# A decoder-layer kernel: which engine resets the semaphores at the end of a block

### Which function is being tuned?

```python
def _layer(x, c, q_pos, past, P, rel):
    mod = jnp.einsum('bd,de->be', jax.nn.silu(c), P['w_ada']) + P['b_ada']
    sh1, sc1, gt1, sh2, sc2, gt2 = [m[:, None, :] for m in jnp.split(mod, 6, axis=-1)]
    h = _rms(x, P['norm_g'][0]) * (1.0 + sc1) + sh1
    qkv_pre, z, b, a, q_nsa, kv_nsa, g_nsa, g_merge = _split(h @ P['w_in'], IN_SIZES)
    ...
    o_a, conv_new, s_new = _deltanet(qkv_pre, z, b, a, conv_buf, s0, P['conv_w'], P['a_log'],
                                     P['dt_bias'], P['onorm_g'])
    ...
    o_b, win_new = _nsa(q_nsa.reshape(B, T, NSA_KV, NSA_G, NSA_DH), g_nsa, kv_nsa, q_pos, nsa_past,
                        P['cmp_pe'], P['cmp_w1'], P['cmp_w2'], rel)
    gate_a, gate_b = jnp.split(jax.nn.sigmoid(g_merge), 2, axis=-1)
    mixed = (gate_a * (o_a @ P['w_oa']) + gate_b * (o_b @ P['w_ob'])) @ P['w_out']
    x = x + gt1 * _rms(mixed, P['norm_g'][1])
    h = _rms(x, P['norm_g'][2]) * (1.0 + sc2) + sh2
    gate, up = jnp.split(h @ P['w_gu'], 2, axis=-1)
    x = x + gt2 * _rms((jax.nn.silu(gate) * up) @ P['w_down'], P['norm_g'][3])
    return x, ...
```

### What does the change do?

Both instructions of the reset, the clear and the increment by START, are issued by GpSimd and no longer by SyncE. Their number, their place behind the barrier and the queue of free semaphores stay as they are.

```diff
     def __exit__(self, *e):
         done = self.ctx.__exit__(*e)
 
         for s in self.sems:
-            self.nc.sync.sem_clear(s)
-            self.nc.sync.sem_inc(s, START)
+            self.nc.gpsimd.sem_clear(s)
+            self.nc.gpsimd.sem_inc(s, START)
             self.pool.idle.append(s)
         return done
```

### Where does the old version spend its time?

The page is one execution under the profiler, slowest core; times in us unless marked ns, Lnnn a source line. Parts: engine busy times, 40 slices in busy tenths (PEclk is TensorE's granted clock), DMA queues, the critical chain, the costliest instruction groups (busy, mean ns, idle before and its releaser), DMA issues. The chain is left out here.

```text
span 1834.5 us, 28998 instructions
## 1 busy us (share of the span) xinstructions
PE 1650.4 (90%) x11733; PEld 1458.3 (79%) x11733; DVE 745.0 (41%) x1290; ACT 556.1 (30%) x899; POOL 177.7 (10%) x177
## 2 busy tenths in 40 slices
PE   3999999999999979969699899889985999997996
PEld 2599999999999979748554454459984999997995
DVE  1145545545545521434243343344536333332223
ACT  3243433433433421100023233242333333331222
POOL 0003223223223210300000000000000000000000
PEclk9899999999999986878779899999997999998997
DMA  6432132132132215269233343452212233333211
GB/s 181 129 93 72 45 104 72 45 104 71 46 104 75 76 35 156 75 175 290 69 95 113 117 135 115 133 190 92 91 66 74 76 90 89 91 90 95 95 63 46
DMA packets 232975, 182.17 MB, mean 99 GB/s; under 512 B 8726, under 2 KB 225295, under 8 KB 232681
## 3 DMA queue, kind: packets, MB, share of 16 engines
q1 hardware_dynamic: 211146, 164.97, 29.9%
q10 hardware_dynamic: 21728, 15.82, 2.9%
HBM read 166.31 MB, written 23.02 MB: 103 GB/s over the span
## 5 line engine op out<-in xcount | busy, mean ns | idle before, releaser
L723 PE MATMUL dn_pg<-proj_xh,dn_wh 128*128 128x260 f32 x960 | 200.7, 290 | 6.6 <-DVE dn_wl L1034 6.1
L723 PE MATMUL dn_pg<-proj_xh,dn_wl 128*128 128x260 f32 x960 | 199.5, 289 | 0.0
L723 PE MATMUL dn_pg<-proj_xl,dn_wh 128*128 128x260 f32 x960 | 198.3, 288 | 0.0
L251 PE MATMUL gu_ps<-fh_xh,gu_wh 128*128 128x260 f32 x704 | 142.9, 284 | 19.1 <-DVE gu_wl L320 19.1
L723 PEld LDWEIGHTS dn_pg<-proj_xh,dn_wh 128*128 128x128 f32 x960 | 148.4, 190 | 8.1 <-DVE dn_wl L1034 7.5
L723 PEld LDWEIGHTS dn_pg<-proj_xh,dn_wl 128*128 128x128 f32 x960 | 148.7, 190 | 0.0
L723 PEld LDWEIGHTS dn_pg<-proj_xl,dn_wh 128*128 128x128 f32 x960 | 148.5, 190 | 0.0
L251 PE MATMUL gu_ps<-fh_xh,gu_wl 128*128 128x260 f32 x704 | 142.8, 285 | 0.0
L251 PE MATMUL gu_ps<-fh_xl,gu_wh 128*128 128x260 f32 x704 | 142.7, 285 | 0.0
L251 PEld LDWEIGHTS gu_ps<-fh_xh,gu_wh 128*128 128x128 f32 x704 | 109.7, 190 | 19.5 <-issue 19.5
L251 PEld LDWEIGHTS gu_ps<-fh_xh,gu_wl 128*128 128x128 f32 x704 | 109.6, 190 | 0.0
(11 more groups left out here) (477 smaller groups left out, 3261.6 us busy)
## 6 DMA issues: line engine op xcount, KB each, us to landing
all_ring<-in_w_gu SPq DMA_DIRECT2D x44, 512.0 KB, 5.1
all_ring<-in_w_in SPq DMA_DIRECT2D x32, 512.0 KB, 6.5
att_ada<-in_w_ada SPq DMA_DIRECT2D x16, 1024.0 KB, 5.4
dn_xs<-in_w_in SPq DMA_DIRECT2D x24, 512.0 KB, 3.8
fd_ring<-in_w_down SPq DMA_DIRECT2D x8, 1408.0 KB, 6.2
fr_ada<-in_w_ada SPq DMA_DIRECT2D x8, 1024.0 KB, 8.7
all_ring<-in_cache_sel_kv SPq DMA_DIRECT2D x64, 128.0 KB, 2.2
all_ring<-in_cache_win_kv SPq DMA_DIRECT2D x16, 512.0 KB, 6.5
```

The lines of the kernel that those rows point to most:

```text
L251: last = pe.matmul(self.ps[:, j, c, 0:HALF], w[:, j, k, :], x[:, k0 + k, c * HALF:(c + 1) * HALF], start=(k0 + k == 0 and w is self.wh and ...
L723: last = pe.matmul(pg[:, j, c, 0:HALF], w[:, j, k, :], x[:, k, c * HALF:(c + 1) * HALF], start=(k == 0 and term == 0), stop=(k == KD - 1 a ...
```

### What were the times without the change?

| what | before |
| --- | --- |
| median of 3 runs | 1833.33 us |
| the profiled execution | 1835.8 us, its span 1834.5 us |
| TensorE matmul (PE) | 1650.4 us busy, 90% |
| weight load (PEld) | 1458.3 us, 79% |
| VectorE (DVE) | 745.0 us, 41% |
| ScalarE (ACT) | 556.1 us, 30% |
| GpSimd (POOL) | 177.7 us, 10% |
| mean granted TensorE clock | 0.93 of full speed |
| DMA | 182.17 MB, mean 99 GB/s |

### What was predicted before the run?

The prediction took TensorE, 90% busy, to bound the kernel. Waits of 2.9 + 1.3 + 1.1 + 0.7 = 6.0 us, plus 1.0 for clock, less 0.7 for GpSimd, gave 6.3 us off 1833.3: 1827.0 us, range 1819 to 1832.5.

### Faster or slower?

Faster: a run takes 1.1% less time than it did.

The kernel after the change takes 1815.33 us, the median of 4 runs (1810.75 to 1818.59), against 1834.93 us for the kernel before in the same session (4 runs, 1833.26 to 1838.3): a ratio of 0.9894, 95% interval 0.9876 to 0.9912, or some 19.5 us less. The forecast had the direction and a third of the size.

A forecast was written before the change was run, and what follows sets the result against it.

The forecast's parts named there:

- What bounds the kernel, and how long the resets hold SyncE: Whole kernel: TensorE bounds it, 90% busy; behind dn SyncE's first load comes 6.1 us late for 79 semaphores, some 77 ns each.
- In dn, att, mix, gu and y no early load of SyncE is waited for: At the start of these five blocks: what SyncE's earlier loads save there is worth nothing.
- The wait for the state, 2.9 us: In rd, behind dn: TensorE stood 2.91 us for state loads that came 6.1 us late; all 2.9 us go.
- The clock behind it, 1 us: In rd: without the wait the clock may fall later, small products partly at higher clock; 1 us gained, more possible.
- spi, 1.3 us: Start of spi: the first product waits for a SyncE load; the delay of 17 resets goes, 1.3 us.
- The first loads of the residual and norm (rn) 1.1 us, of the down product (dw) 0.7 us: Starts of rn and dw: first product waits for a SyncE load; 15 resets or 1.1 us, 9 or 0.7 us, go.
- GpSimd's own cost, 0.7 us at the end: Behind the last barrier: 19 resets (1.5 us) end the kernel; GpSimd is allowed 0.7 us more there.
- The strongest case for slower: End and att: a reset costs GpSimd about 400 ns; 8 us lost against 6 won, 1835.5 us; slower by over 0.3%: 0.06.
- GpSimd's memsets have readers with slack: In dn and att: GpSimd's memsets come some microseconds later, and their readers have more slack than that.

### Why was the forecast too small?

The forecast took 6.3 us off, to 1827.0 us, with a range of 1819 to 1832.5. Some 19.5 us came off, to 1815.3.

**The main cause.** The change takes 71 to 77 ns for each reset off the front of SyncE's next block, and SyncE issues that block's first loads there. What counts is whether anyone waits for them. Three places make up the gain, by block lengths over eight profiles: the request block rd behind dn, about 6.7 us (mean 108.6 us in the two kernels where TensorE stood for the state, 101.9 in the five with neither that wait nor filling products); the merge behind att, 6.2 us (152.0 against 145.7); the block spi, which prepares the inputs of the sparse attention, behind rd, 4.8 us (120.4 against 115.6). With 0.7 us in rn to dw and 0.7 us lost at the end this makes 17.7 us; 19.5 were measured, interval 16 to 23. Each of the three was put back alone, and its block was then 6.5, 6.5 and 4.1 us longer than after the change.

- **What bounds the kernel, and how long the resets hold SyncE: right.** TensorE is busy for 90% of the time before, and the forecast took 6.1 us behind dn, 77 ns per reset. The resets behind attention, 57 in 4.06 us, came out at 71 ns. After, SyncE's first load comes within 0.1 us of the other engines' first instruction.

- **"In dn, att, mix, gu and y no early load of SyncE is waited for": wrong, and the largest miss.** mix is the merge, the block behind att, which takes 57 resets. There, before the change, VectorE stood 10.5 us and ScalarE 7.0 us for the gates, with the split of TensorE's next weight tile behind them, and TensorE stood 4.3 us for that split. The wait is in the trace before, but TensorE's row names VectorE. With att's 57 resets alone put back on SyncE the merge took 152.2 us in place of 145.7, and the wait was there again, 5.1 us. All six profiles with these resets on GpSimd lie between 145.5 and 146.0 us.

- **The wait for the state, 2.9 us: right. The clock behind it, 1 us: mis-sized.** The forecast saw the granted clock fall in the stretch of the wait and put 1 us on a later fall. Before, it fell from 2.4 to 1.2 GHz while TensorE stood, 0.8 us before the batch of 128 two-column products began, and these took 27.1 us. After, it fell 5 us into the batch, which took 22.2 us, and came back some 11 us earlier in the block. rd gave 9.6 us in these two profiles.

  Two things are in that. Standing costs its 3 us and about as much again, for the batch then starts later while the clock falls no later: with dn's resets alone put back the clock fell 27.1 us into the block, as after the change, but the batch began 25.1 us into it in place of 21.9. With the late loads left in and the 3 us of standing filled with products of 256 columns, the fall came 30.5 us into the block, the batch took 22.1 us, and rd was 3.3 us shorter. The other thing is scatter: without any wait, the clock fell 2.4 us or 5 us into the batch, rd 104.2 or 100.4 us long. With equal falls compared, the late loads cost 5.9 and 6.6 us, so up to 3.7 of the 9.6 us are chance. The forecast's reading that the clock was at full speed up to 709 us holds from 693 us on; at the block's start it was 0.50 (685 to 691 us).

  The Trainium skill, "TensorE: Matmul & The Clock Gate", section "HAM oscillation — how this bites in real kernels", says that a long enough wait for a DMA between two bursts throttles the array, so that the next burst starts cold. The trace before looks like that (0.50 from the batch's start). In the kernel with dn's resets alone put back the batch began at full clock and lost it 2 us later, and without a wait the clock fell as soon after the last wide product, 2.2 and 2.3 us against 2.1, so that the wait alone does not account for the fall here.

- **spi, 1.3 us: right place, mis-sized.** The forecast priced the lateness of the page table's load alone. In the block the first loads of the page cache need that table. Coming 1.2 us late, it also came behind two weight loads of 512 KB that ScalarE issues at the block's start, and its own time rose from 1.2 to 4.6 us. With rd's 17 resets alone put back the first page product came 13.4 us into the block, as before (13.3), in place of 10.5. The Trainium skill, "DMA: Bandwidth & Descriptors", section "Queues, rings and completion order", says that each DMA engine goes round its queues packet by packet. The longer time of the small load agrees with sharing of that kind; no run here shows the engines' own order. The block grew by 4.1 us there, 1.2 more than the first product; 0.9 of that was a longer wait for the second group of pages, and the rest is open.

- **The first loads of the residual and norm (rn) 1.1 us, of the down product (dw) 0.7 us: right as waits** (7.7 to 6.7 us, and 7.9 to 7.3), 1.0 us by the length of rn, gu and dw. In the kernel with only dn's and att's resets moved these blocks took 440.1 us with their own resets on SyncE, against 439.2 to 440.3 with them on GpSimd, so a total this small drowns in the scatter.

- **GpSimd's own cost, 0.7 us at the end: close.** 1.4 us became 2.0 for 19 resets, some 105 ns each. The strongest case for slower, 400 ns a reset, is far off. That GpSimd's memsets have readers with slack held for the kernel: the memset in attention came 3.5 us into the block, and VectorE stood 4.3 us for it, but its next wait for TensorE shrank from 10.8 to 8.2 us, and TensorE did not stand for it.

### What carries over to other kernels?

Put housekeeping behind a barrier on the engine that nobody waits for at the next block's start; the one that issues the loads is the last that should have it. To find what a later load costs, don't stop at the bottleneck engine's waits for DMA: follow each of its waits for another engine back to what that engine had waited for just before. Where a stretch with small products follows a wait, count the wait and about as much again in clock (3.0 and 3.6 us for 3 us here), and expect some 3.7 us of scatter between executions on top.

### What did the runs show that was not expected?

- The 128 two-column products keep TensorE busy without a gap, and yet its clock is at half within 5.4 us of their start in every kernel, and comes back some 3 to 6 us after dense products resume.
- The moment of the fall varies and is worth 3.7 us of rd by itself: 100.3 to 100.5 us in three kernels, 104.2 in one whose rd was the same.
- A load of the page table (0.1 KB) was read 1.2 to 1.4 us after its issue when level with two 512 KB loads, and 4.1 to 4.6 us after it when issued 1.2 to 1.6 us behind them.
- A clear with its increment takes 71 to 77 ns on SyncE and some 105 ns on GpSimd; the clear alone is 25 and 44 ns in the trace:

```profile
L111 SPq EVENT_SEMAPHORE_RANGE_CLEAR  x294: 25/25/49, 91.1 to 1834.5; - x147
```

```profile
L111 POOLq EVENT_SEMAPHORE_RANGE_CLEAR  x294: 44/44/48, 89.9 to 1815.2; - x147
```
